# Chunk attention packed into 72 steps with three score pairs, and eight output-projection tiles placed after it

## What was changed

1. A group of G ≥ 1 is walked in five steps in place of eight units: small key tiles are put side by side in one pair of banks, so that every step is 512 columns a head (`chunk_steps`). A group of G = 0 has three steps of 512, 512 and 256 columns. That is 72 steps in all. The matmuls themselves are the same ones; a step has one exponential, and still one bias addition and one clearing for each key tile that needs it.
2. Score pairs rotate over p0, p1 and p3. A "ct" transpose takes a turn of the same rotation. Scores are issued three steps ahead of the values, one at a time.
3. No fill work is left in the chunk part. The eight ("vp", 1, ...) units go to the end of the fill list of the differential part. The 16 "wh" halves become eight whole "wo" tiles, which with the layer norm and transposes of block 0 stand between the last chunk step and the first cross-attention scores.

```diff
-        return [0, 3, 1, 2]
-    return [kt for n in range(4) for kt in (4 * G - 4 + n, 4 * G + n)]
+        return [(0,), (1, 3), (2,)]
+    return [(4 * G - 2, 4 * G - 4), (4 * G,), (4 * G - 1,), (4 * G - 3, 4 * G + 2), (4 * G + 1, 4 * G + 3)]
...
-    c = [(("vp", 1, h, mt), 0.44, 0) for h in range(4) for mt in range(2)]
-    for G in range(2):
-        behind = max(m for m in range(N_DIFF, len(ATT)) if ATT[m][1] == G) + 5
-        wo = [(("wh", t, half), 1.75, behind) for t in range(4 * G, 4 * G + 4) for half in range(2)]
...
-    return d, c
+    return d + [(("vp", 1, h, mt), 0.44, 0) for h in range(4) for mt in range(2)]
...
+    o.append(("A", N_DIFF + 2))
+    for m in range(N_DIFF, len(ATT)):
+        if m + 3 < len(ATT):
+            o.append(("A", m + 3))
+        values(m)
+    return o, [u for m in sorted(later) for u in later[m]]
...
-    o += affine(0, 0) + scores(0, wo[8:9], cast(0, 1) + wo[9:10] + affine(0, 1) + wo[10:12])
+    o += wo[:1] + last_heads + wo[1:5] + cast(0, 0) + wo[5:8] + turn(0, 0) + affine(0, 0)
+    o += scores(0, wo[8:9], cast(0, 1) + wo[9:10] + affine(0, 1) + wo[10:12])
...
-        elif k == "A":
+        elif k == "A" and it[1] < N_DIFF:
             take(it, f"p{it[1] % 2}")
...
+        elif k in ("A", "ct") or (k == "dt" and chunk_turn[0]):
+            take(it, ("p0", "p1", "p3")[chunk_turn[0] % 3])
+            chunk_turn[0] += 1
...
-                        j0, j1 = chunk_geom(G, kt)
-                        for t in range(2):
-                            rows = slice(t * 64, t * 64 + 64)
-                            j = e.matmul(PS[b + t][:, 0:j1 - j0], QKT[rows, 12 + hp, kt * 128:(kt + 1) * 128],
-                                         QKT[rows, 8 + hp, 128 * kt + j0:128 * kt + j1], start=True, stop=True)
+                        for kt, at_, j0, j1 in segments(m):
+                            for t in range(2):
+                                rows = slice(t * 64, t * 64 + 64)
+                                j = e.matmul(PS[b + t][:, at_:at_ + j1 - j0], QKT[rows, 12 + hp, kt * 128:(kt + 1) * 128],
+                                             QKT[rows, 8 + hp, 128 * kt + j0:128 * kt + j1], start=True, stop=True)
```

More of the change, by code:

```diff
@@ L59, with segments, masks, biases @@
 ROPE = [(4 * half + c, G) for G in range(NG) for half in range(2) for c in range(4)]
-MASKED = [m for m in range(len(ATT)) if (ATT[m][1] == ATT[m][3] if m < N_DIFF else chunk_geom(ATT[m][1], ATT[m][3])[1] > 576)]
-BIASED = [m for m in range(N_DIFF, len(ATT)) if chunk_geom(ATT[m][1], ATT[m][3])[0] < 256]
+def segments(m):
+    out, at = [], 0
+    for kt in ATT[m][3]:
+        j0, j1 = chunk_geom(ATT[m][1], kt)
+        out.append((kt, at, j0, j1))
+        at += j1 - j0
+    return out
+def masks(m):
+    if m >= N_DIFF:
+        return [x for x in segments(m) if x[3] > 576]
+    return [None] if ATT[m][1] == ATT[m][3] else []
+def biases(m):
+    return [x for x in segments(m) if x[2] < 256] if m >= N_DIFF else []
+def up_to(m, what):
+    return sum(len(what(n)) for n in range(m + 1))
 def group_of(m):
@@ L142, in fill @@
     def fill(m, part):
-        f = fills[0] if m < N_DIFF else fills[1]
-        while f and f[0][2] <= m and owed[0] > part * f[0][1]:
-            unit, us, _ = f.pop(0)
+        while fills and owed[0] > part * fills[0][1]:
+            unit, us, _ = fills.pop(0)
             o.append(unit)
@@ L149, in values @@
     def values(m):
-        fill(m, 0.2 if opens(m) else 1.2)
+        if m < N_DIFF:
+            fill(m, 0.2 if opens(m) else 1.2)
+            owed[0] += rate
         o.append(("V", m))
-        owed[0] += rates[0 if m < N_DIFF else 1] * share(m)
         if m == 96:
@@ L164, in values @@
         o.extend(later.pop(m, []))
-    for m in range(0, len(ATT), 2):
+    for m in range(0, N_DIFF, 2):
         first = closes(m)
@@ L178, in attention_order, with cross_order @@
         values(m + 1)
[L179 to L184, removed]
+    o.append(("A", N_DIFF + 2))
[4 more added lines that the diff above has]
+    return o, [u for m in sorted(later) for u in later[m]]
+def cross_order(last_heads):
     o = []
@@ L255, in psum_plan @@
     holder = {}
-    turn = [0]
+    turn, chunk_turn = [0], [0]
     def take(key, slot):
@@ L800, in _ @@
                             e.wait_ge(s_ones, 3)
[L801 to L804, removed]
-                                j = e.matmul(PS[4 + t][:, (c0 + n) * 65:(c0 + n + 1) * 65], p[:, t, n * 128:(n + 1) * 128],
-                                             VB[:, kt, 2 * hp + t, 0:65], start=opens(m) and n == 0, stop=False,
-                                             skip_group_check=True)
+                        for x, (kt, at_, j0, j1) in enumerate(segments(m)):
+                            c0 = (128 * kt + j0 - G * 512) // 128
+                            for n in range((j1 - j0) // 128):
+                                for t in range(2):
+                                    j = e.matmul(PS[b + t][:, (c0 + n) * 65:(c0 + n + 1) * 65],
+                                                 p[:, t, at_ + n * 128:at_ + (n + 1) * 128], VB[:, kt, 2 * hp + t, 0:65],
+                                                 start=opens(m) and x == 0 and n == 0, stop=False, skip_group_check=True)
                     if closes(m):
@@ L858, in _ @@
                     done(chain(PS[b], [(VT[:, 2 * h + r, mt * 128:(mt + 1) * 128], w[:, 2 * h + r, :]) for r in range(2)]), it)
-                elif k == "wh":
-                    t, half = it[1:]
-                    G = t // 4
-                    if t % 4 == 0 and half == 0:
-                        emptied(e, ("dt", 2 * G), ("dt", 2 * G + 1), *[("ct", G, hp) for hp in range(4)])
-                    b = claim(it)
-                    done(chain(PS[b], [(YC(c, t * 128, (t + 1) * 128), wcols(14 + half)[:, c, :]) for c in range(KC)]), it)
                 elif k == "wo":
@@ L1010, in _ @@
                     else:
-                        j0, j1 = chunk_geom(ATT[m][1], ATT[m][3])
-                        w = j1 - j0
-                        if m in BIASED:
-                            e.wait_ge(s_bias, BIASED.index(m) + 1)
+                        w = sum(j1 - j0 for _, _, j0, j1 in segments(m))
+                        if biases(m):
+                            e.wait_ge(s_bias, up_to(m, biases))
                         empties(e.activation(p[:, :, 0:w], pspair(b)[:, :, 0:w], AF.Exp, scale=0.125), it)
```

69 lines of the change are left out of this document (25 added, 44 removed).

## The program it belongs to

```
h = x @ w_in                                   # split into two head groups
ya = diff_attention(rope(qa), rope(ka), va)    # 4 heads, causal over chunks of 64
yb = chunk_rel_attention(qb, kb, vb, rel_bias) # 8 heads of 64, own chunk + 8 chunks back
x = layer_norm(alpha * x + concat(ya, yb) @ w_o)
x = layer_norm(alpha * x + cross_attention(x, mem))   # 4 heads, 256 memory tokens
x = layer_norm(alpha * x + relu(x @ w_up)**2 @ w_down)
```

## Baseline

| | before |
|---|---|
| median of 3 runs | 1225.99 us (1225.69 to 1226.2) |
| the profiled execution, its own time | 1225.08 us |
| its span (slowest core, 7) | 1223.5 us (cores from 1214.1) |
| PE, DVE, ACT, POOL busy | 88%, 49%, 42%, 26% |

### One profiled run, no edit

One profiled execution on the slowest core, in us unless ns is written; L12 is line 12 of the kernel. 1 busy time (PEld: TensorE's weight loads), 2 busy tenths in 40 slices (PEclk: granted clock), 3 DMA queues, 4 the chain that ended last, 5 costly groups with the idle time before them and its releaser, 6 DMA issues.

```text
span 1223.5 us, 19443 instructions; the slowest of 8 cores (1214.1 to 1223.5 us)
## 1 busy us (share of the span) xinstructions
PE 1078.9 (88%) x6912; PEld 547.3 (45%) x6912; DVE 600.7 (49%) x937; ACT 510.9 (42%) x671; POOL 316.3 (26%) x252
## 2 busy tenths in 40 slices
PE   3999889989887577776899989999999999999994
PEld 1454455555574233333444434444444444444442
DVE  2345226364634744434284656593333333334897
ACT  3453554656565344534546685630131023002442
POOL 3445000000010000000660969492000000000677
PEclk9999998999999667656799999999999999999997
DMA  9904302020476640000300240304314040301123
GB/s 149 197 1 70 70 1 36 1 36 1 62 113 135 131 115 1 1 1 1 104 1 1 32 73 1 49 22 69 43 27 70 1 69 8 62 6 30 69 87 120
DMA packets 40812, 63.14 MB, mean 52 GB/s; under 512 B 2192, under 2 KB 28176, under 8 KB 40720
## 3 DMA queue, kind: packets, MB, share of 16 engines
q0 software_dynamic: 31760, 38.28, 21.3%
q1 hardware_dynamic: 8960, 23.63, 5.7%
HBM read 89.68 MB, written 8.39 MB: 80 GB/s over the span
## 4 chain that ended last, share of the span: by engine, by line
PE 69%; DVE 13%; ACT 8%; issue 7%; DMA 1%; DVEq 1%; POOL 0%; ACTq 0%; POOLq 0%
PE psall L706 57%; PE psall L793 3%; PE psall L918 2%; ACT arena L1015 2%; PE psall L765 2%; ACT arena L1009 2%; PE psall L773 2%; DVE psall L1261 2%; PE psall L712 1%; DMA arena<-x 1%; DVE arena L1301 1%; ACT arena L1040 1%; DVE arena L1170 1%; DVE arena L1387 1%; DVE arena L1171 1%
## 5 line engine op out<-in xcount | busy, mean ns | idle before, releaser
L706 PE MATMUL psall<-arena 128*128 128x512 bf16 (+1 forms) x3584 | 805.6, 384 | 23.5 <-DVE arena L1248 7.6
L706 PEld LDWEIGHTS psall<-arena 128*128 128x128 bf16 x3584 | 350.2, 100 | 442.4 <-issue 73.6
L1073 ACT ACTIVATE arena<-psall 128x1024 f32<-128x1024 f32 x64 | 65.2, 1023 | 300.7 <-PE psall L706 300.1
L1009 ACT ACTIVATE arena<-psall 128x1024 bf16<-128x1024 f32 (+1 forms) x144 | 131.4, 978 | 75.8 <-PE psall L765 75.6
L1362 DVE TENSOR_TENSOR arena<-arena 128x1024 bf16<-128x1024 f32 x64 | 108.1, 1701 | 109.8 <-ACT arena L1073 109.8
L1015 ACT ACTIVATE arena<-psall 128x1024 bf16<-128x1024 f32 (+3 forms) x112 | 75.7, 704 | 90.9 <-DVE psall L1261 60.8
L647 POOL TENSOR_TENSOR arena<-arena 128x1024 f32<-128x1024 f32 x32 | 82.3, 2571 | 64.5 <-ACT arena L1045 64.5
L793 PE MATMUL psall<-arena 128*128 128x129 bf16 x1088 | 81.4, 226 | 15.6 <-DVE arena L1161 11.6
L1387 DVE TENSOR_TENSOR arena<-arena,psall 128x1024 f32<-128x1024 f32 x47 | 57.3, 1219 | 70.8 <-PE psall L706 70.8
L793 PEld LDWEIGHTS psall<-arena 128*128 128x128 bf16 x1088 | 68.7, 101 | 35.2 <-issue 28.6
L649 POOL TENSOR_TENSOR arena<-arena 128x1024 f32<-128x1024 f32 x32 | 79.8, 2493 | 4.9 <-POOL arena L647 0.4
(11 more groups left out here) (119 smaller groups left out, 886.1 us busy)
## 6 DMA issues: line engine op xcount, KB each, us to landing
arena<-x SPq DMA_DIRECT2D x4, 2048.0 KB, 15.6
arena<-w_up POOLq DMA_DIRECT2D x8, 1024.0 KB, 14.4
arena<-w_down POOLq DMA_DIRECT2D x8, 1024.0 KB, 10.9
out<-arena SPq DMA_DIRECT2D x15, 512.0 KB, 2.6
arena<-w_in POOLq DMA_DIRECT2D x6, 1024.0 KB, 11.4
arena<-x POOLq DMA_DIRECT2D x16, 256.0 KB, 19.5
arena<-lnp SPq DMA_DIRECT2D x3, 1024.0 KB, 10.2
arena<-arena SPq DMA_DIRECT2D x32, 64.0 KB, 6.0
```

What stands on the lines that cost most here:

```text
L706: i = e.matmul(out, lhs, rhs, start=n == 0, stop=n == len(pairs) - 1)
L1009: empties(e.activation(p[:, :, 0:w], pspair(b)[:, :, 0:w], AF.Exp, scale=0.125), it)
L1073: empties(e.activation(rl[n % 2].rearrange("p (t n) -> p t n", t=2), pspair(b), AF.Relu), it)
```

## On the chip

Change in run time: -4.1%.

The changed kernel takes 1175.89 us (median of 4 runs, 1175.45 to 1176.55) against 1226.1 beside it: ratio 0.9591, 95% interval 0.9575 to 0.9608, 50.2 us faster. I had forecast 1171 with a range of 1160 to 1192, so direction and range held, and so did the loop that I took to set the pace. The gain was 5 us smaller than my sum, whose terms were off by more than that, in both directions. Some executions, whatever the kernel, are some per cent longer while the cores of one half of the chip show a lower clock; all times and ratios here leave them out.

A forecast was written before the change was run, and what follows sets the result against it. Bound from 396 to 592 us by fill work at a low clock and a scores-bias-exponential chain. Terms summed to 140.3 in place of 195.8 us, gaining 55.5 from 1225.1: forecast 1171, range 1160 to 1192.

The forecast's parts named there:

- the loop that I took to set the pace: In a packed group: last exponential, scores, values, normalisation, opening values, fifth step's scores, biases, exponential; 6.8 us at low clock.
- The stretch 396 to 592: Chunk attention, 195.8 us to the first cross-attention scores: fill work and a chain of scores, bias and exponential.
- The packed group, 6.4 us: Each of twelve G ≥ 1 groups: 6.8 us at low clock, 5.8 at high, 6.4 at clock 0.66; 76.8 us together.
- the branch from 7.2 us on: Case of chunk groups taking between 7.2 us and today's time, up to 1191 us in all; chance 0.18.
- the discount for the clock: In the twelve groups: PE's busy share stays about as now, so clock 0.66, giving 6.4 us in place of 6.8.
- G = 0, 28 us: The four G = 0 groups: DVE is the limit at 25.3 us, plus 2.7, so 28 in place of 37.4.
- The vp units, 3.0 us: Eight vp units moved into the differential stage: 16 matmuls, mostly paid there, 3.0 us, bounds 0 and 3.5.
- Eight tiles, transposes and their stall, 33.8 us: After chunk attention: eight wo tiles 28.3 us, block 0's transposes 2.0, PE standing 3.5 for DVE's copies.
- lost-cover rival: Chunk stage: the projection halves cost nothing where they stood, so taking them out saves nothing; 1232 us, chance 0.02.
- Packing without effect: Rival: chunk groups stay at 8.1 us and only the moved tiles gain; 1191 us; groups from 7.2 us to today's 0.18.
- serial steps: Rival: each chunk step begins only when the one before has left ACT; groups 13.4 us, 1254 us, chance 0.04.
- A better clock: Rival: PE is granted the full clock in chunk attention; groups take 5.8 us, 1164 us, chance 0.21.

The follow-up runs named there:

- b_vp_moved_only: The kernel before, with only the eight vp units moved from the start of chunk attention to the end of the differential fill list; 1206.5 us, ratio 0.9853.
- w_transposes_covered: The changed kernel with block 0's transposes ahead of output-projection tile 7 and its layer norm a tile earlier; 1169.8 us, ratio 0.9544.
- p2: The changed kernel with packed steps but only two score pairs, the old order and transposes in the two single banks; 1185.1 us, ratio 0.9671.

## Looking back

### Why the prediction was right, and where its terms were off

- *The stretch 396 to 592 is where time can be had, and it has two sorts of work.* Right. All behind it stayed: from the first cross-attention scores to the end 631.9 us before, 630.0 after.
- *The packed group, 6.4 us.* This is the term that was mis-sized: 7.41 on the slowest core and about 6.9 on the mean ((111.3 − 29.8 + 1.3) / 12), 10.9 us in all (86.4 where I had 75.5). On the slowest core that is the branch from 7.2 us on, which had a chance of 0.18. The loop was the right one. The walk at the low clock gave 6.76. It lacked 0.32 us for PE going from scores to values and back every 0.55 us and not every 0.43 or 0.46 (three times), 0.15 for values to normalisation (0.25, not 0.1), 0.22 for normalisation to values (0.36, not 0.14) and 0.07 for the opening values themselves; it had 0.10 too much for the pair of biases (1.03). 6.76 + 0.66 = 7.42. The other part was the discount for the clock: I took the 0.66 of before because PE's busy share would stay about the same. The share rose, from 117 of 162 us to 69.7 of 86, and the clock of the slowest core was 0.50 throughout. In k_scores_twice the same stretch, with each score matmul issued twice, had 1.00. The Trainium skill ("TensorE: Matmul & The Clock Gate", section "Why this matters for your kernels") warns of long idle gaps between bursts of matmuls. PE's longest wait in these groups was 1.1 us, and the clock of this core was low all the same. So 1176 us, the sum that I gave for all twelve groups at the lower clock, came close, but these rows are no case of that rule.
- *G = 0, 28 us.* 29.8 measured, within its bounds; DVE busy 20.5 of 26 us.
- *The vp units, 3.0 us.* Mis-sized: nothing on the mean over cores (393.2 before, 393.1 after). On the two slowest cores, 7 before and 6 after, the first chunk scores even came 3.4 us earlier, chance between cores, which gave my sum 6.4 us back. That is luck: 3.4 us of how near the total came are no merit of it. What they did where they stood I had only as part of the G = 0 stage; b_vp_moved_only shows 6 us there.
- *Eight tiles, transposes and their stall, 33.8 us.* 35.2, with 4.1 of stall for 3.5. That the stall also drops the clock for the first scores I had not priced; w_transposes_covered gains 6.3 us in that stretch where the wait alone was 4.1.
- *The sum.* 55.5, plus 6.4, minus 1.8, 10.9 and 1.4, plus 1.9 behind it, is 49.7; the spans differ by 49.6.
- *Where the 50 us come from.* I laid 61 us of the old stage to the fill work as such. The runs split the gain otherwise, by their ratios: 9 us are due to the halves' places in the old order, 9 to the vp units, 6 to moving the tiles, 17 to packing and 10 to the third pair, each to 2 or 3 us and each with what it did to the clock. Of the lost-cover rival something was true: moving tiles took 38.7 us out and put 32.8 back.
- *The rivals.* Packing without effect and serial steps are out by p2 and the period. A better clock came only in part: two groups each of cores 4 and 7 had the full one and took 6.17 us, where my walk had 5.8, and the slowest core had none of it.

### What to carry to other kernels

Walk the loop that closes through the slowest hand-over (here one accumulator pair, normalised between groups) and move whatever stands in a queue behind that wait without needing it; here this one edit was worth 18 us, 8 to 11 of them by the order and the rest by the clock that came with it. When fill work leaves a stage, price the stage at the lower clock, and read the clock and the period on every core, not only on the slowest. Before crediting a change with its idea, redo the old order with the same work dealt elsewhere: 9 of these 50 us were the luck of the old dealing. And compare two orders at the same level of the clock, group by group: here the means over cores made two gains look independent that were not.

### What the runs showed of the hardware

Issuing each of 224 score matmuls twice made the kernel about 4 us faster, as the granted clock of the slowest core's stage went from 0.50 to 1.00 (1.2 to 2.4 GHz) and a group from 7.41 to 6.8 us. With the same program, cores of one run were granted 0.50 to 0.65 in that stage (422 to 500 us), and a wait of 4.1 us between dense stretches was followed by matmuls at 0.266 us in place of 0.217. At the low clock a step of scores (two 512-column matmuls) followed by eight 65-column ones took 0.54 or 0.55 us each, also where the two were split into four of 384 and 128 columns.
